# One opening transfer, own tokens by TensorE, and constant products behind the last expert columns of an encoder block

## The diff under test

One transfer now brings x and the packed tables, 2048 + 616 words to a row, into one tile. The own tokens in quarter form are no longer in the tables: TensorE multiplies the first 32 rows of x by a unit matrix into PSUM, ScalarE copies the result to `xqs`, and the first normalisation of x in place waits for these products. The vectors to be spread come as one transfer of 16 rows in place of three transfers; the 0/1 matrices for them are made by GpSimd. Their tile no longer lies in a weight slot, so that the eighth piece waits for nothing. Behind each of the expert columns 24 to 31 TensorE does one or two more products of the unit matrix with a constant tile, into a PSUM bank that nobody reads.

```diff
-K_TABLE, K_WF, K_CHAN, K_SMALL, K_POS, K_XQ, K_END = 0, 304, 432, 560, 608, 616, 616 + QC
+WIN_PITCH, X_PITCH = 2 * WEND + 256, 2 * D + K_END + 256
 
...
+KEEP = {**{n: (512, 512) for n in range(GATHERS - 8, GATHERS - 3)}, GATHERS - 3: (512,), GATHERS - 2: (128,),
+        GATHERS - 1: (256,)}
...
-        STAGE = SLOT[7]
-        rows4 = at("rows4", STAGE, R_END + NI * HD)
-        bias_row = at("bias_row", STAGE + 1216, AW + FW)
...
+        R1, R2, R3 = top[0], top[0] + 2048 + K_END, top[0] + 4096 + K_END
+        top[0] += 6144 + K_END
+        hn_packed = at("hn_packed", R1, 2048 + K_END)
+        hn, packed = hn_packed[:, 0:2048], hn_packed[:, 2048:2048 + K_END]
...
-            sp.dma_start(hn[:, :], x[:, 0:2 * D]).then_inc(in_x, 16)
-            sp.dma_start(packed[:, :], pack).then_inc(in_pack, 16)
+            sp.dma_start(hn_packed[:, :], x[:, 0:2 * D + K_END]).then_inc(in_x, 16)
 
             for n in (*range(16), PEERQ, PEERQ + 1, GATE2, GATE2 + 1):
                 slot = piece[n % 8]
-                if n == 7:
-
-                    sp.wait_ge(pe_wcs, 1)
                 if n in (8, 10, 12, 14):
 
                     sp.wait_ge(pe_win, (n - 8) // 2 + 1)
...
+            pool.memset(sel16[0:16, :], 1.0).then_inc(ones_pool, 1)
+            pool.wait_ge(ones_pool, 2)
+            sel4 = sel16[0:16, :].rearrange("p (c j t) -> p c j t", c=4, j=NJ)
+            pool.affine_select(sel4, sel4, [[-4, 4], [-1, NJ], [0, OWN]], ALU.is_equal, 0.0, base=0,
+                               channel_multiplier=1).then_inc(sel_ok, 1)
...
-            act.dma_start(bias_row[0:1, :], in_bias).then_inc(in_bias_row, 16)
-            act.dma_start(rows4[0:4, :], rows).then_inc(in_rows, 16)
-            act.dma_start(row_open[0:4, :], open_rows).then_inc(in_open, 16)
-            act.wait_ge(in_pack, 16)
+            act.dma_start(rows16[0:16, :], rows).then_inc(in_rows, 16)
+            act.wait_ge(in_x, 16)
             act.activation(csil[:, :], smalls[:, M_C:M_C + 8], ACT.Silu).then_inc(csil_ok, 1)
+            act.wait_ge(pe_xq, 1)
+            act.activation(xqs[:, :], bank(5, 0, QC), ACT.Copy).then_inc(xq_ok, 1)
...
+                if t == 0:
+                    dve.wait_ge(pe_xq, 1)
...
             pe.wait_ge(ones_ok, 1)
-            pe.wait_ge(in_bias_row, 16)
+            pe.wait_ge(sel_ok, 1)
+            pe.wait_ge(in_rows, 16)
+
+            def spread(dst, chunk, a, n, start=True, stop=False):
+
+                return mm(dst, sel16[0:16, 128 * chunk:128 * chunk + 128], rows16[0:16, a:a + n], start=start, stop=stop,
+                          skip_group_check=True)
+
             for t in range(2):
-                for n in range(0, AW, 512):
-                    e = min(n + 512, AW)
-                    mm(PS[:, 1536 * t + n:1536 * t + e], ones[0:1, :], bias_row[0:1, n:e], start=True, stop=False,
-                       skip_group_check=True)
-
-            pe.wait_ge(in_pack, 16)
+                for c in range(AW // QC):
+                    n = 1536 * t + QC * c
+                    spread(PS[:, n:n + QC], c, R_BIAS, QC, start=n % 512 == 0)
+            for c in range(2):
+                last = spread(PS[:, 3072 + 512 * c:3584 + 512 * c], c, 0, 512, stop=True)
+            last.then_inc(pe_rows, 1)
+
+
             pe.wait_ge(ident_ok, 1)
-            pe.wait_ge(in_rows, 16)
-            pe.wait_ge(in_open, 16)
-            for n in range(0, R_END, 512):
-                last = mm(PS[:, 3072 + n:3072 + n + 512], sel4, rows4[0:4, n:n + 512], start=True, stop=True)
-            last.then_inc(pe_rows, 1)
+            pe.wait_ge(in_x, 16)
+            for j in range(NJ):
+                last = mm(PS[32 * j:32 * j + 32, 2560:2560 + QC], ident[0:32, 0:32], hn3[0:32, 0, QC * j:QC * j + QC],
+                          start=True, stop=True)
+            last.then_inc(pe_xq, 1)
 
             for t in range(2):
                 pe.wait_ge(hn_ok, t + 1)
                 for k in range(KD):
+                    if t == 0 and k == 2:
+                        pe.wait_ge(xq_ok, 1)
                     if t == 0 and k == 4:
                         pe.wait_ge(rows_ok, 1)
                     last = flip(bank(FLIP[k // 2], (k % 2) * S + t * 128, (k % 2) * S + t * 128 + 128),
@@ -797,11 +815,11 @@
                         last.then_inc(pe_hnT, 1)
 
             pe.wait_ge(hnT_ok, 4)
-            mm(bank(6, 0, NI * HD), sel4, rows4[0:4, R_END:R_END + NI * HD], start=True, stop=False,
-               skip_group_check=True)
+            spread(bank(6, 0, NI * HD), *R_QUERY, NI * HD)
+            pe.wait_ge(sum_ok, 1)
             for n in range(2):
-                mm(bank(6, 192 + 64 * n, 256 + 64 * n), bias_row[0:1, AW + 128 * n:AW + 128 * n + 128],
-                   const[0:1, T_SUM:T_SUM + 64], start=False, stop=False, skip_group_check=True)
+                mm(bank(6, 192 + 64 * n, 256 + 64 * n), rows16[0:16, R_BIAS + 128 * n:R_BIAS + 128 * n + 128],
+                   sum16[0:16, :], start=False, stop=False, skip_group_check=True)
 
             for h0 in (0, 64):
                 for n in range(2):
...
                 last.then_inc(pe_y, 1)
+
+                for width in KEEP.get(n, ()):
+                    mm(bank(7, 0, width), ident, packed[:, 0:width], start=True, stop=True)
...
-        pack[:, K_XQ:K_XQ + QC] = xq
-        in_maps.append({"x": xr, "pack": pack, **shared})
+        xr = np.concatenate([xr, pack, np.zeros((128, X_PITCH - 2 * D - K_END), np.float32)], 1)
+        in_maps.append({"x": xr, **shared})
```

More of the change, by code:

```diff
@@ L33 @@
 WK, WV, WQ, WF, WEND = 0, AW, 2 * AW, 3 * AW, 3 * AW + FW
-PITCH = 4096 + 256
-WIN_PITCH, X_PITCH = 2 * WEND + 256, 2 * D + 256
 T_MASK, T_SEQ, T_SUM, T_FREQ, T_IOTA, T_END = 0, 64, 192, 256, 288, 304
 R_GAIN1, R_BIAS1, R_GAIN2, R_BIAS2, R_END = (n * QC for n in range(5))
-R_GATE1, R_BOUT, R_GATE2, R_SPREAD = (n * QC for n in range(4))
-R_OPEN_END = R_SPREAD + 128
+R_GATE1, R_BOUT, R_GATE2, R_QUERY, R_BIAS, R_ALL = (2, 0), (2, QC), (3, 0), (3, QC), 512, 768
 M_C, M_SCALE1, M_SHIFT1, M_SCALE2, M_SHIFT2, M_VALUE, M_END = 0, 8, 16, 24, 32, 40, 46
-K_TABLE, K_WF, K_CHAN, K_SMALL, K_POS, K_XQ, K_END = 0, 304, 432, 560, 608, 616, 616 + QC
+K_TABLE, K_WF, K_CHAN, K_SMALL, K_POS, K_END = 0, 304, 432, 560, 608, 616
+PITCH = 4096 + 256
+WIN_PITCH, X_PITCH = 2 * WEND + 256, 2 * D + K_END + 256
 SLOTS = 9
@@ L61, with peer_encoder @@
 LATE = 2
+KEEP = {**{n: (512, 512) for n in range(GATHERS - 8, GATHERS - 3)}, GATHERS - 3: (512,), GATHERS - 2: (128,),
+        GATHERS - 1: (256,)}
 LOW_DVE = 512
-def peer_encoder(nc, x, pack, rows, open_rows, in_bias, ada1, win, wmid, skt,
+def peer_encoder(nc, x, rows, ada1, win, wmid, skt,
                  peer_uv, out):
@@ L89, in peer_encoder @@
         experts = at("experts", SLOT[4], SLOTS * 2 * D)
-        STAGE = SLOT[7]
-        rows4 = at("rows4", STAGE, R_END + NI * HD)
-        bias_row = at("bias_row", STAGE + 1216, AW + FW)
         win_hi = [at(f"win_hi{q}", SLOT[2 * q], 2 * 2 * AW, f32r) for q in range(4)]
         win_lo = [at(f"win_lo{q}", SLOT[2 * q + 1], 2 * WEND, f32r) for q in range(4)]
-        R1, R2, R3 = top[0], top[0] + 2048, top[0] + 4096
-        top[0] += 6144
-        hn = at("hn", R1, 2048)
+        R1, R2, R3 = top[0], top[0] + 2048 + K_END, top[0] + 4096 + K_END
+        top[0] += 6144 + K_END
+        hn_packed = at("hn_packed", R1, 2048 + K_END)
+        hn, packed = hn_packed[:, 0:2048], hn_packed[:, 2048:2048 + K_END]
         keys = at("keys", R1, 2 * AW)
@@ L115, in peer_encoder @@
         acc, rope_w = at("acc", top[0] - 2 * NI * S, 512), at("rope_w", top[0] - 2 * NI * S + 512, 192)
-        rowq, row_open = new("rowq", R_END), new("row_open", R_OPEN_END)
-        x1, gate1, gate2, tq, hq = (new(n, QC) for n in ("x1", "gate1", "gate2", "tq", "hq"))
-        ht = at("ht", top[0] - 5 * QC, 2 * 2 * S)
+        rowq, rows16, sel16 = new("rowq", R_END), new("rows16", R_ALL), new("sel16", 4 * 128)
+        xqs, x1, gate1, gate2, tq, hq = (new(n, QC) for n in ("xqs", "x1", "gate1", "gate2", "tq", "hq"))
+        ht, sum16 = at("ht", top[0] - 5 * QC, 2 * 2 * S), at("sum16", top[0] - QC, 64)
         qr = at("qr", top[0] - 5 * QC, 2 * NI * HD)
@@ L127, in peer_encoder @@
         qz = new("qz", NH * OWN)
-        packed = new("packed", K_END)
         const, smalls = packed[:, K_TABLE:K_TABLE + T_END], packed[:, K_SMALL:K_SMALL + M_END]
         wf, chans = packed[:, K_WF:K_WF + 128], packed[:, K_CHAN:K_CHAN + 128]
-        poss, xqs = packed[:, K_POS:K_POS + 3].bitcast(i32), packed[:, K_XQ:K_XQ + QC]
-        ones = new("ones", 128)
+        poss = packed[:, K_POS:K_POS + 3].bitcast(i32)
+        ones = new("ones", 8)
         csil, csilr = new("csil", 8), new("csilr", KD * OWN)
@@ L172, in peer_encoder @@
         same_token = same_t[:, :]
-        sel4 = row_open[0:4, R_SPREAD:R_OPEN_END]
         own = same_t[:, 0:OWN]
@@ L176, in peer_encoder @@
         iota16 = const[:, T_IOTA:T_IOTA + 16]
```

(41 more changed lines are left out.)

## The computation

```python
h = _normalize(x) * (1.0 + scale1) + shift1
proj = h @ w_in[i] + b_in[i]          # fourier 256 | q 768 | k 768 | v 768
...
mix = jnp.concatenate([mix_a, mix_b], axis=-1) @ w_out[i] + b_out[i]
x = _layer_norm(DEEPNORM_ALPHA * x + (1.0 + gate1) * mix, ln1_gain[i], ln1_bias[i])
h = _normalize(x) * (1.0 + scale2) + shift2
ffn = _peer(h, w_peer_q[i], peer_subkeys[i], peer_u[i], peer_v[i])
x = _layer_norm(DEEPNORM_ALPHA * x + (1.0 + gate2) * ffn, ln2_gain[i], ln2_bias[i])
# in _peer, for each token: 128 pairs (expert id, gate)
act = gelu(einsum('ced,cd->ce', peer_u[ids], t))
y = einsum('ce,ced->cd', gates * act, peer_v[ids])
```

## The kernel as it stood

| | before |
| --- | --- |
| median time | 251.48 us |
| time of the profiled execution | 250.98 us |
| its span, slowest core (all cores 247.4 to 249.2) | 249.2 us |
| TensorE busy | 154.6 us (62%) |
| VectorE busy | 144.3 us (58%) |
| ScalarE busy | 49.0 us (20%) |
| GpSimd busy | 67.9 us (27%) |
| moved by transfers | 79.98 MB, mean 321 GB/s |
| request to landing, x (1024 KB) | 6.9 us |
| request to landing, packed tables (436 KB) | 8.2 us |

### Profiler output for the unedited kernel

How to read it: one execution, slowest core, us unless ns; L and a number is a source line. 1 busy time by engine, 2 the same in 40 slices (tenths; PEclk the granted TensorE clock), 3 DMA queues, 4 the chain that set the end, 5 groups by cost and what they waited for, 6 DMA issues and landing times.

```text
span 249.2 us, 3065 instructions; the slowest of 8 cores (247.4 to 249.2 us)
## 1 busy us (share of the span) xinstructions
PE 154.6 (62%) x1178; PEld 89.9 (36%) x1178; DVE 144.3 (58%) x339; ACT 49.0 (20%) x99; POOL 67.9 (27%) x78
## 2 busy tenths in 40 slices
PE   5779999589876997899876250653333333333351
PEld 2258976477655773676443020000000000000010
DVE  0486568794978265523317988865454444435474
ACT  2242250503214032340122003100000000000030
POOL 1488430803308000000002730462333333320000
PEclk9999999979997796899999775555555555555555
DMA  6999999999999999999999999999999999999950
GB/s 176 304 315 330 345 342 333 341 345 337 354 337 339 358 334 335 350 339 344 329 349 337 337 350 316 337 355 338 337 354 330 342 330 335 313 313 346 312 199 21
DMA packets 9104, 79.98 MB, mean 321 GB/s; under 512 B 1017, under 2 KB 1145, under 8 KB 1922
## 3 DMA queue, kind: packets, MB, share of 16 engines
q1 hardware_dynamic: 4176, 46.19, 55.0%
q0 software_dynamic: 4896, 33.56, 39.9%
q10 hardware_dynamic: 18, 0.04, 0.1%
HBM read 79.65 MB, written 0.13 MB: 320 GB/s over the span
## 4 chain that ended last, share of the span: by engine, by line
DMA 31%; PE 28%; DVE 27%; issue 6%; ACT 6%; POOL 1%; POOLq 0%; SPq 0%; DVEq 0%; ACTq 0%
DMA experts<-peer_uv,ids 18%; DMA experts<-peer_uv,late_ids 9%; PE PS L844 7%; PE PS L900 5%; DVE acc L532 4%; DMA packed<-pack 3%; DVE experts L742 3%; PE PS L830 3%; DVE win_lo L538 2%; PE PS L766 2%; PE PS L822 2%; DVE hT_lo L582 2%; PE PS L1034 2%; PE PS L1000 1%; PE PS L963 1%
## 5 line engine op out<-in xcount | busy, mean ns | idle before, releaser
L1034 PE MATMUL PS<-experts,wsel 128*32 128x256 f32 x256 | 34.6, 634 | 61.8 <-DVE wsel L745 60.0
L742 DVE CUSTOM_DVE_ANT_0 experts<-experts,PS 128x1024 f32<-128x1024 f32 x32 | 39.0, 1220 | 30.6 <-DMA experts<-peer_uv,ids 30.5
L362 POOL DMA_INDIRECT experts<-peer_uv,ids x30 | 28.6, 955 | 102.2 <-DVE ids L713 53.4
L1034 PEld LDWEIGHTS PS<-experts,wsel 128*32 128x32 f32 x256 | 6.5, 140 | 89.6 <-DVE wsel L745 87.1
L350 POOL TENSOR_TENSOR win_lo<-slot,win_hi 128x1024 fp32r<-128x1024 f32 x8 | 20.1, 2515 | 34.6 <-ACT win_hi L410 34.5
L844 PE MATMUL PS<-win_hi,hT_hi 128*128 128x512 f32 x48 | 22.7, 474 | 6.7 <-DVE win_lo L538 6.0
L900 PE MATMUL PS<-slot,csilr 128*32 128x256 f32 x256 | 19.7, 463 | 6.3 <-DMA slot<-wmid 6.3
L482 ACT ACTIVATE act_w<-dots 128x1 f32<-128x1 f32 x32 | 6.5, 203 | 80.3 <-DVE dots L742 80.3
L532 DVE SCALAR_TENSOR_TENSOR acc<-slot,csil,acc 128x512 f32<-128x512 f32 x28 | 21.1, 752 | 1.0
L844 PE MATMUL PS<-win_lo,hT_hi 128*128 128x512 f32 x48 | 21.3, 443 | 0.0
L844 PE MATMUL PS<-win_hi,hT_lo 128*128 128x512 f32 x48 | 21.0, 438 | 0.0
(11 more groups left out here) (194 smaller groups left out, 201.8 us busy)
## 6 DMA issues: line engine op xcount, KB each, us to landing
slot<-wmid SPq DMA_DIRECT2D x11, 2048.0 KB, 21.9
slot<-win SPq DMA_DIRECT2D x8, 1280.0 KB, 35.8
slot<-ada SPq DMA_DIRECT2D x4, 2048.0 KB, 32.2
slot<-wmid SPq DMA_DIRECT2D x2, 1024.0 KB, 18.5
hn<-x SPq DMA_DIRECT2D x1, 1024.0 KB, 6.9
skT<-skt SPq DMA_DIRECT2D x1, 512.0 KB, 20.4
experts<-peer_uv,ids POOLq DMA_INDIRECT x30, 24.0
packed<-pack SPq DMA_DIRECT2D x1, 436.0 KB, 8.2
```

The lines of the kernel that those rows point to most:

```text
L362: pool.indirect_dma_start(expert(n), None, peer_uv, bass.IndirectOffsetOnAxis(ap=ids[:, n:n + 1], axis=0))\
L742: dve.tensor_tensor_reduce(out=u, in0=u, in1=PS[:, 2048:3072], scale=1.0, scalar=0.0, op0=ALU.mult, op1=ALU.add, accum_out=dots[:, n:n + 1 ...
L1034: last = mm(quad(2, 0, j), wsel3[:, n, :], expert_v(n)[:, QC * j:QC * j + QC], start=n == 0, stop=n == GATHERS - 1)
```

## Forecast, written ahead of the run

The prediction took the transfers to bound the kernel, their engines 0.99 busy in the middle. Its gains, 0.4 + 0.3 + 0.75 = 1.45 us, gave 250.0 us from 251.48, between 248.7 and 251.4.

## On the chip

Change in run time: +0.52%.

The changed kernel takes 252.27 us (median of 11 runs, 251.48 to 254.38) against 251.41 us of the kernel before in the same rounds: the ratio is 1.0052, 95% interval 1.0029 to 1.0074. Measured again on another chip it was 1.0036 (1.0010 to 1.0063). The change makes the kernel slower by about 0.4 to 0.5%. The profiled execution took 252.27 us; its slowest core, core 3, spans 250.5 us, against 249.2 before. The mean of the eight cores' spans rose less, from 248.4 to 248.9 us.

The account below looks back on a forecast made before the run.

Parts of the forecast that it names:

- 131 KB fewer, 0.4 us: Table transfer: the own tokens, 128x256 words, are no longer transferred; at 339 GB/s that takes 0.4 us off the stream.
- Longer rows in the opening, 0.3 us: Opening, 217 GB/s over its first 9.5 us: one transfer of longer rows mends a small part, 0.3 us allowed.
- The early chain 1.5 to 2 us later: Opening's compute: spread products run from about 3 to 12.5 us, then own tokens; first normalisation waits, 1.5 to 2 us later.
- The delay costs nothing at the end: Middle: transfers have work queued throughout at a share of 0.99, so the later early chain should cost nothing.
- The tail, 0.75 us: Exposed end: kept products raise the clock from 0.50; last eight products save 0.65 us, statistics products a little, 0.75 together.
- share 0.99: Middle stage: transfer engines 0.99 busy, taken to mean work is queued throughout and the early delay costs nothing.
- the term for the small vectors: Transferred bytes: the small vectors change by a few KB; no time of its own was given in the sum.
- The prediction's own rival: Late opening delays middle weights' requests, a queue dries some 2 us, clock stays low: 252.8 us; slower by over 0.5%: 0.07.

Follow-up runs that it names:

- the kernel at 339.4: Changed kernel, but the own tokens come in quarter form by a small transfer of their own, without TensorE's products; 253.10 us against 252.18, ratio 1.0024.

## Looking back

### Why the prediction was wrong

The prediction said 250.0 us, within 248.7 to 251.4, and faster by 0.6%; the kernel takes 252.27 us, a ratio of 1.0052 (and 1.0036 on a second chip). Its terms one by one:

- **131 KB fewer, 0.4 us.** The bytes fell from 79.98 to 79.87 MB, worth 0.3 us at 340 GB/s. Right, and the only gain that the stream delivered.
- **Longer rows in the opening, 0.3 us.** Nothing came: 289.9 GB/s before and 288.9 after over the first 26 us (mean of the cores). With only x and the tables put in one transfer, the kernel before took 0.9997 of its time. The term should have been zero. The Trainium skill, in "Perfetto Trace Analysis", section "DMA Optimizations", recommends larger transfers chiefly for those under 2 KB. The rows here were of 3.4 and 8 KB before and 10.4 KB after, and the trace agrees that there was little to win.
- **The early chain 1.5 to 2 us later.** It was 6.2 us: the first normalisation began at 17.77 us in place of 11.53. The spread products had been taken to start near 3 us and started at 5.54, when the small vectors landed; and ScalarE's table load of 1.28 us, which the kernel before ran at 9.64 us, right behind its first activation, now came behind the copy of the own tokens, at 15.88.
- **The delay costs nothing at the end.** Right for 5 us: the kernel before with only the own tokens taken by TensorE, 5 us late, took 1.0005 of its time. Not right for more: with a delay of 6 to 7 us and nothing else it took 1.0087. The changed kernel stands at that edge: its first normalisation begins at 17.4 us on the mean of the cores, against 17.6 with the delay alone, and one core of eight is past the edge in each of its two profiles (three of eight in that of the kernel without the constant products). On such a core the share of the transfer engines fell to 0.66 and the rate to 188 GB/s between 100 and 104 us. The prediction read "share 0.99" as an unlimited reserve; the share says that the queue is not empty, not how much is in it.
- **The tail, 0.75 us.** The clock rose as predicted, the last eight products took 0.64 us in place of 1.08 by the timeline and the statistics products 0.40 in place of 0.62. From the start of the last products to the end it was 6.6 us in place of 7.2. The constant products alone gave 0.9983 (0.9963 to 1.0002), 0.4 to 0.6 us. The mechanism is right, the size somewhat less: 0.46 us had been taken from 64 products in one run, and a group of eight by itself needs 0.64 at a granted clock of 1.00. The granted clock was 0.50 from 210 us to the end before, and 1.00 from 232 to 246 us after; TensorE had been busy without a gap from 224.4 us on when it rose. The Trainium skill, in "Perfetto Trace Analysis", section "Matmul Optimizations", says that the matmul engine scales its power with its use; the rows agree.

**The step that failed** is the term for the small vectors: the prediction said that they change by a few KB and put their new transfer, products and place at nothing, without a reason. With it the sum took the rate of the stream in the middle as given, 339 GB/s, and changed only the bytes and the ends. The changed kernel streams more slowly through stages that the diff does not touch. From 26 to 95 us, with the transfer engines fully busy, it moved 339.8 GB/s against 342.6 before (+0.6 us), and from 95 to 135 us 332.8 against 341.1 (+1.0 us), as means of the eight cores, one execution each.

**The main cause**, by exclusion, is the small vectors' part: their transfer as 16 rows, the spread products from it, and their tile taken out of a weight slot, so that the eighth weight piece waits for nothing. Each other part, added alone to the kernel before, costs nothing that its interval shows: the constant products 0.9983, the one transfer 0.9997, the own tokens by TensorE 1.0005. The changed kernel with its own tokens put back into the table, and so without any late opening, still took 1.0051 (1.0035 to 1.0067), and with the wait of the eighth piece back as well 1.0035 (1.0016 to 1.0054); with the own tokens by a transfer of their own it took 1.0024 (1.0008 to 1.0041). If the costs add, and the constant products gain what they gained alone, this part is worth 0.4 to 0.7% (1.0024 to 1.0051, divided by 0.9983 and 0.9997), an estimate of 1.1 to 1.8 us, in which the saving of the constant products is hidden. Together with the gains that did not come (0.3 us of the opening, 0.1 of the bytes, 0.15 to 0.35 of the tail) that makes 1.7 to 2.6 us, and the prediction was off by 2.3.

In the trace the part shows in the rate of the weights stage, 26 to 95 us. Rates are best compared on one chip (the changed kernel had 339.8 GB/s on one and 337.4 on another), and on each of three chips every kernel with the part lies below those without it: 339.4 and 337.2 against 340.0 and 340.1; 337.4 against 340.0; 336.9 and 337.5 against 340.6. Before and after the whole change it was 342.6 and 339.8. Most lie about 0.8% lower, which over 69 us is 0.6 us, so it explains a third to a half of the estimate; the rest is spread over stages where both the order of the work and the rate differ. These are single executions, and the kernel at 339.4 hardly stands apart.

Why the rate falls is not settled. It is neither the lateness (340.1 with the delay alone) nor the length of the rows (340.0 with the one transfer alone), and putting the eighth piece's wait back left it at 337.5. What remains is the place of the input tensors in memory, which moves when three small tensors become one, the place of tiles in SBUF, and whatever the small transfer does ahead of 26 us. None of these was tried. The part was not run alone either; its cost is what is left over. The late opening may add to it on a core that it pushes too far, by an amount that these intervals don't resolve: with and without it the changed kernel had 1.0036 to 1.0052 and 1.0024 to 1.0051. The prediction's own rival, in which the later opening reaches the weight requests and the time ends at 252.8 us, was close in number (252.27) and did happen on one core, but its mechanism is not the main cause: without the lateness the loss stayed.

### What to carry to other kernels

In a kernel like this one, whose stream is the bound, a rate that is 1% lower outweighed an opening or a tail that is mended; compare GB/s stage by stage at a share of 1.00 before looking at the engines. A share near 1 doesn't tell how late the next request may come: list the times of the requests on every core, since the slowest core sets the time and it takes one that falls behind. And when several parts are changed at once, add each alone: here the part that looked harmless carried the loss, and the one with the visible 5 us delay cost nothing. Compare such rates on one chip: here those of the same kernel differed by 0.7% between two profiles on two chips.

### What the runs showed of the hardware that was not expected

Two cores take the stream from each other. Windows of core 7 of the changed kernel show 188 GB/s from 100 to 104 us, where its queue ran dry; in the same stretch and the next its neighbour, core 6, was faster than any stage mean:

```profile
100.00:104.00 4.00, 2.79 (x34) 1.76 (x34) 2.02 (x6) 1.21 (x4) 0.00 (x0) 1.00 0.99 385
104.00:108.00 4.00, 4.00 (x62) 2.50 (x58) 2.50 (x12) 2.90 (x11) 0.00 (x0) 1.00 1.05 406
108.00:114.00 6.00, 5.50 (x101) 4.66 (x105) 0.69 (x2) 1.40 (x2) 0.00 (x0) 1.00 0.99 270
```

In the kernel before the two moved 328 and 348 GB/s from 100 to 104 us. The other traces with a dry core show the same. In the second profile of the changed kernel, on another chip, it was core 6 that ran dry from 102 to 104 us, and core 7 that was faster:

```profile
102.00:104.00 2.00, 1.50 (x14) 0.78 (x18) 1.97 (x5) 0.35 (x1) 0.00 (x0) 0.79 0.67 197
102.00:104.00 2.00, 1.31 (x24) 0.81 (x24) 1.17 (x4) 0.06 (x1) 0.00 (x0) 1.00 0.99 418
```

With only the first square root delayed, core 1 fell to 188 GB/s and core 0 rose to 393 in these 2 us, and core 4 fell to 262 and core 5 rose to 451. So a share of 1.00 at 340 GB/s is not the limit of a core's own transfer engines, and bytes that a late core doesn't ask for are partly taken by its neighbour. "HBM Reference" of the Trainium skill, section "Specifications (TRN2)", says that two cores share the bandwidth of one domain and that one alone can exceed its share; the rows of cores 6 and 7 agree.

TensorE ran at the speed of its lower clock in the opening, although the column of the granted clock says 1.00 there. The spread products took 8.87 us for 12 records of 256 and 4 of 512 columns, 1.73 ns a column; before the change the first of them took 5.45 us for 4 of 256 and 4 of 512, 1.77 ns. Two groups of kept products near the end of the changed kernel, of 4 records of 512 columns each, give the measure for both levels:

```profile
225.44 3.78 PE L1055 MATMUL PS<-hn_packed,ident 128*128 128x512 f32 x4
230.06 1.98 PE L1055 MATMUL PS<-hn_packed,ident 128*128 128x512 f32 x4
```

The first took 1.85 ns a column at a granted clock of 0.50, the second 0.97 at 1.00. Products of one shape in the kernel before, slowest core, show the step itself, though the column says 1.00 from 33 to 36 us and from 37 to 40:

```profile
35.54 0.63 PE L844 MATMUL PS<-win_hi,hT_hi 128*128 128x512 f32 x1
38.30 0.39 PE L844 MATMUL PS<-win_hi,hT_hi 128*128 128x512 f32 x1
...
53.41 0.63 PE L844 MATMUL PS<-win_hi,hT_hi 128*128 128x512 f32 x1
```

The third, from 51 to 54 us where the column says 0.50, took what the first did. A 1.00 in that column at the start of a trace is therefore to be checked against the length of known products.
